# Routed experts' down projection: second half of the weights from one fp32 product to three fp32r products

**Trace summary.** The page is one execution under the profiler, slowest core; times in us unless marked ns, Lnnn a source line. Parts: engine busy times, 40 slices in busy tenths (PEclk is TensorE's granted clock), DMA queues, the critical chain, the costliest instruction groups (busy, mean ns, idle before and its releaser), DMA issues.

```text
span 2462.5 us, 41094 instructions
## 1 busy us (share of the span) xinstructions
PE 2314.9 (94%) x10680; PEld 1748.9 (71%) x10681; DVE 1436.3 (58%) x2219; ACT 1311.4 (53%) x2086; POOL 494.3 (20%) x484
## 2 busy tenths in 40 slices
PE   6899999999999998998998998999999999999993
PEld 6777888997777777884464676777777776776772
DVE  6567411104555553164266576787777877777775
ACT  5158411115666664100241476777777776776774
POOL 0000000000000000000010244444444443444442
PEclk8999999999999999999999999999999999999997
DMA  7111122210111112765050699979899899899996
GB/s 270 39 47 48 52 68 69 82 39 18 44 52 44 35 43 103 268 211 183 0 202 10 215 299 379 328 190 281 246 301 339 251 303 321 257 303 365 291 294 202
DMA packets 175275, 436.69 MB, mean 177 GB/s; under 512 B 11825, under 2 KB 100042, under 8 KB 157530
## 3 DMA queue, kind: packets, MB, share of 16 engines
q1 hardware_dynamic: 134842, 277.42, 30.5%
q0 software_dynamic: 40144, 158.12, 23.2%
q10 hardware_dynamic: 208, 0.07, 0.0%
HBM read 356.63 MB, written 79.46 MB: 177 GB/s over the span
## 4 chain that ended last, share of the span: by engine, by line
PE 73%; DMA 9%; DVE 5%; issue 5%; ACTq 3%; ACT 3%; DVEq 1%; SPq 0%; POOLq 0%; POOL 0%
PE PS L761 17%; PE PS L762 16%; PE PS L763 16%; DMA W<-in_w_e_dram 6%; PE PS L1157 4%; PE PS L993 4%; PE PS L897 3%; PE PS L947 3%; PE PS L1130 2%; PE PS L1044 2%; ACTq L523 2%; DMA moe_sum_dram<-yo,sidx 2%; PE PS L925 1%; PE PS L1051 1%; PE PS L842 1%
## 5 line engine op out<-in xcount | busy, mean ns | idle before, releaser
L1851 DVE TENSOR_TENSOR W13l<-W,W13h 128x1024 fp32r<-128x1024 f32 x408 | 488.0, 1220 | 64.7 <-ACT W13h L1495 63.3
L1495 ACT ACTIVATE W13h<-W 128x1024 fp32r x404 | 415.2, 1054 | 52.8 <-DMA W<-in_w_e_dram 49.1
L761 PE MATMUL PS<-W13h,xTh 128*128 128x512 f32 x808 | 328.7, 407 | 31.8 <-DVE xTl L1851 29.9
L761 PE MATMUL PS<-hH,Wh 128*128 128x512 f32 x768 | 316.9, 413 | 6.8 <-DVE Wl L1626 6.7
L763 PE MATMUL PS<-W13h,xTl 128*128 128x512 f32 x808 | 320.7, 397 | 0.0
L762 PE MATMUL PS<-W13l,xTh 128*128 128x512 f32 x808 | 319.5, 395 | 0.0
L763 PE MATMUL PS<-hH,Wl 128*128 128x512 f32 x768 | 301.3, 392 | 0.0
L762 PE MATMUL PS<-hL,Wh 128*128 128x512 f32 x768 | 301.2, 392 | 0.0
L1626 DVE TENSOR_TENSOR Wl<-Wraw,Wh 128x1024 fp32r<-128x1024 f32 x64 | 78.1, 1223 | 241.9 <-ACT Wh L1214 241.6
L726 POOL DMA_INDIRECT moe_sum_dram<-yo,sidx x101 | 186.3, 1844 | 159.1 <-DMA moe_sum_dram<-yo,sidx 57.5
L1157 PE MATMUL PS<-W,hTf 128*128 x404 | 206.9, 593 | 0.0
(11 more groups left out here) (327 smaller groups left out, 4095.3 us busy)
## 6 DMA issues: line engine op xcount, KB each, us to landing
W<-in_w_e_dram SPq DMA_DIRECT2D x192, 1024.0 KB, 9.2
Wraw<-in_w_in_dram SPq DMA_DIRECT2D x56, 512.0 KB, 3.7
AW<-in_w_ada_dram POOLq DMA_DIRECT2D x8, 2048.0 KB, 13.4
AW<-in_w_ada_dram SPq DMA_DIRECT2D x8, 1024.0 KB, 19.6
XS<-in_x_dram SPq DMA_DIRECT2D x4, 1024.0 KB, 8.3
Wraw<-in_w_proj_rnn_dram SPq DMA_DIRECT2D x8, 512.0 KB, 3.5
gated_dram<-gateT POOLq DMA_DIRECT2D x8, 512.0 KB, 3.5
heads_hi_dram<-oTh POOLq DMA_DIRECT2D x8, 512.0 KB, 2.9
```

What stands on the lines that cost most here:

```text
L761: pe.matmul(dst, lh, rh, start=first, stop=False)
L1495: act.activation(W13h[:, b, :, 2 * c:2 * c + 2, :], W13[:, ds(par, 1), :, 2 * c:2 * c + 2, :].rearrange("p o w k n -> p (o w) k n"), ACT.C ...
L1851: dve.tensor_tensor(out_, whole, exact.bitcast(fp32), ALU.subtract).then_inc(s, 1)
```

**Old kernel.**

| what | value |
|---|---|
| time, median of 3 runs | 2459.64 us (2459.36 to 2460.05) |
| the profiled execution's own time | 2464.14 us |
| its span | 2462.5 us |
| busy over the span: TensorE, VectorE, ScalarE, GpSimd | 94%, 58%, 53%, 20% |
| mean granted TensorE clock | 0.976 |
| plain fp32 down products (line 1157), 404 records | 206.9 us |
| traffic | 436.69 MB, mean 177 GB/s |

**Reference program.**

```python
def body(acc, blk):
    tok, wt, e = blk
    xb = x_pad[tok]                                        # (128, 1024)
    hb = jax.nn.silu(xb @ w1_e[e]) * (xb @ w3_e[e])        # (128, 256)
    yb = (hb @ w2_e[e]) * wt[:, None].astype(xb.dtype)     # (128, 1024)
    return acc.at[tok].add(yb.astype(acc.dtype)), None
```

**Change tried.** Both halves of the down matrix now go through the three-term form: ScalarE rounds two pieces of 128x1024 instead of one, VectorE forms two rests instead of one, and the hidden block is rounded whole in one instruction of 128x256 instead of two of 128x128. TensorE makes six fp32r products per output half, where it made three and one in fp32. The loaded down matrix is released once its rests are formed, no longer after its products. ScalarE rounds three quarters of the up matrices straight behind the gate and the rows, and one quarter ahead; before it rounded one behind and three ahead. VectorE's order follows. The last pair of rounds of each loop is written out behind it. The gathers from the third block on carry a bounds check, by which rows of padding slots are not fetched. Some small tiles change their addresses.

```diff
-        W2h = at("W2h", TMP, [P, D], f32r)
-        W2l = at("W2l", TMP + 8, [P, D], f32r)
+        W2h = at("W2h", TMP, [P, FT, D], f32r)
+        W2l = [at("W2l0", TMP + 8, [P, D], f32r), at("W2l1", 198, [P, D], f32r)]
...
-        hTh = at("hTh", TMP + 42.5, [P, P], f32r)
-        hTf = at("hTf", TMP + 42.5 + .5, [P, P])
+        hTh = at("hTh", TMP + 42.5, [P, FT, P], f32r)
+        hTl = at("hTl", TMP + 43.5, [P, FT, P], f32r)
...
-                hold(sp, s_w2l, last)
-                hold(sp, ro["dn"], last + 1)
+                hold(sp, s_w2l, FT * last)
                 expert_down(e + 2, b)
...
-            def gather(g, b):
+            def gather(g, b, first=False):
                 lq(pool.tensor_copy(idxb[:, b:b + 1], tokT[:, ds(g, 1)]))
-                pool.indirect_dma_start(xg[:, b, :], None, h2d, bass.IndirectOffsetOnAxis(idxb[:, b:b + 1], 0))\
+                skip = {} if first else dict(bounds_check=T - 1, oob_is_err=False)
+                pool.indirect_dma_start(xg[:, b, :], None, h2d, bass.IndirectOffsetOnAxis(idxb[:, b:b + 1], 0), **skip)\
                     .then_inc(s_rows_gathered[b], 16)
...
-            with pool.Fori(0, np_) as i:
+            with pool.Fori(0, np1) as i:
...
+            add(2 * np1, 0, 32 * np1 + 32)
+            add(2 * np1 + 1, 1, 32 * np1 + 48)
+            add(2 * np1 + 2, 0, 32 * np1 + 64)
...
             def block_down(g):
-                par = expert_raw(pe, g)
                 hold(pe, s_hl, g + 1)
-                hold(pe, s_w2l, g + 1)
+                hold(pe, s_w2l, FT * g + FT)
                 hold(pe, ro["ya"], g + 1)
                 for half in range(2):
                     n = slice(half * HALF, (half + 1) * HALF)
-                    split(PS[:, 4 + half, :], hTh[:, :], hTl[:, :], W2h[:, n], W2l[:, n], True, False)
-                    last = pe.matmul(PS[:, 4 + half, :], hTf[:, :],
-                                     W2[:, ds(par, 1), 1, n].rearrange("p o n -> p (o n)"), start=False, stop=True)
+                    for f in range(FT):
+                        last = split(PS[:, 4 + half, :], hTh[:, f, :], hTl[:, f, :], W2h[:, f, n], W2l[f][:, n],
+                                     f == 0, f == FT - 1)
                 last.then_inc(ro["dn"], 1)
...
-            with pe.Fori(0, np_) as i:
+            with pe.Fori(0, np1) as i:
                 for j in range(2):
                     g = 2 * i + j + 1
                     turn_block(g - 1)
                     block_up(g, 1 - j)
                     turn_rows(g + 1, j, 16 * i + 32)
                     block_down(g - 1)
-            turn_block(2 * np_)
-            block_down(2 * np_)
+            for j in range(2):
+                g = 2 * np1 + j + 1
+                turn_block(g - 1)
+                block_up(g, 1 - j)
+                if j == 0:
+                    turn_rows(g + 1, j, 16 * np1 + 32)
+                block_down(g - 1)
+            turn_block(2 * np1 + 2)
+            block_down(2 * np1 + 2)
...
-                act.activation(W2h[:, :], W2[:, ds(par, 1), 0, :].rearrange("p o n -> p (o n)"), ACT.Copy)\
-                    .then_inc(s_w2h, 1)
+                for f in range(FT):
+                    act.activation(W2h[:, f, :], W2[:, ds(par, 1), f, :].rearrange("p o n -> p (o n)"), ACT.Copy)\
+                        .then_inc(s_w2h, 1)
...
             def hidden_exact(g):
                 hold(act, ro["hT"], g + 1)
-                act.activation(hTf[:, :], PS[:, 6, P:2 * P], ACT.Copy).then_inc(s_hh, 1)
-                act.activation(hTh[:, :], PS[:, 6, 0:P], ACT.Copy).then_inc(s_hh, 1)
+                act.activation(hTh[:, :, :].rearrange("p f n -> p (f n)"), PS[:, 6, 0:FE], ACT.Copy).then_inc(s_hh, 1)
...
+            def round_(g, b, more=True, after=True):
+                down = regs(g)
+                here = expert_raw(act, g + 1) if more else None
+                up_ = regs(g + 2) if more and after else None
+                gate_block(g, b)
+                if more:
+                    rows_exact(g + 1)
+                    up_exact((here, None), 1 - b, [1, 2, 3])
+                hidden_exact(g)
+                down_exact(down, g)
+                outputs(g - 1, 1 - b, 16 * g)
+                if up_ is not None:
+                    up_exact(up_, b, [0], g + 1)
             up_exact(regs(1), 1, range(4))
             gate_block(0, 0)
-            def tail(g, b, more=True):
-                down, here = regs(g), expert_raw(act, g + 1)
-                up_ = regs(g + 2) if more else None
...
-                gate_block(g, b)
-                rows_exact(g + 1)
-                up_exact((here, None), 1 - b, [3])
-                hidden_exact(g)
-                down_exact(down, g)
-                if more:
-                    up_exact(up_, b, [0], g + 1)
-                outputs(g - 1, 1 - b, 16 * g)
-                if more:
-                    up_exact(up_, b, [1, 2])
             rows_exact(1)
             hidden_exact(0)
             down_exact(regs(0), 0)
-            up_exact(regs(2), 0, range(3), 1)
+            up_exact(regs(2), 0, [0], 1)
             for b in range(2):
                 act.wait_ge(s_shared_stored[b], 16 * TT // 2)
             with act.Fori(0, np1) as i:
                 for j in range(2):
-                    tail(2 * i + j + 1, 1 - j)
-            tail(2 * np1 + 1, 1)
-            tail(2 * np1 + 2, 0, more=False)
+                    round_(2 * i + j + 1, 1 - j)
+            round_(2 * np1 + 1, 1, after=False)
+            round_(2 * np1 + 2, 0, more=False)
             outputs(2 * np1 + 2, 0, 32 * np1 + 48)
...
             def down_rest(par, g):
-                hold(dve, s_w2h, g + 1)
-                rest(W2l[:, :], W2[:, ds(par, 1), 0, :].rearrange("p o n -> p (o n)"), W2h[:, :], s_w2l)
+                for f in range(FT):
+                    hold(dve, s_w2h, FT * g + f + 1)
+                    rest(W2l[f][:, :], W2[:, ds(par, 1), f, :].rearrange("p o n -> p (o n)"), W2h[:, f, :], s_w2l)
...
             def hidden_rest(g):
-                hold(dve, s_hh, 2 * g + 2)
-                rest(hTl[:, :], PS[:, 6, 0:P], hTh[:, :], s_hl)
+                hold(dve, s_hh, g + 1)
+                rest(hTl[:, :, :].rearrange("p f n -> p (f n)"), PS[:, 6, 0:FE],
+                     hTh[:, :, :].rearrange("p f n -> p (f n)"), s_hl)
+            def round_(g, j, more=True):
+                down = expert_raw(dve, g - 1)
+                hidden_rest(g - 1)
+                down_rest(down, g - 1)
+                if more:
+                    up_ = expert_raw(dve, g + 1)
+                    up_rest(up_, g + 1, j, [0])
+                hidden_block(g, 1 - j)
+                if more:
+                    rows_rest(g + 1, j)
+                    up_rest(up_, g + 1, j, [1, 2, 3])
             up_rest(expert_raw(dve, 1), 1, 1, range(4))
             hidden_block(0, 0)
             rows_rest(1, 1)
-            with dve.Fori(0, np_) as i:
+            with dve.Fori(0, np1) as i:
                 for j in range(2):
-                    g = 2 * i + j + 1
-                    down, up_ = expert_raw(dve, g - 1), expert_raw(dve, g + 1)
-                    hidden_rest(g - 1)
-                    down_rest(down, g - 1)
-                    up_rest(up_, g + 1, j, range(2))
-                    hidden_block(g, 1 - j)
-                    rows_rest(g + 1, j)
-                    up_rest(up_, g + 1, j, range(2, 4))
-            hidden_rest(2 * np_)
-            down_rest(expert_raw(dve, 2 * np_), 2 * np_)
+                    round_(2 * i + j + 1, j)
+            round_(2 * np1 + 1, 0)
+            round_(2 * np1 + 2, 1, more=False)
+            hidden_rest(2 * np1 + 2)
+            down_rest(expert_raw(dve, 2 * np1 + 2), 2 * np1 + 2)
```

More of the change, by code:

```diff
@@ L197, in layer @@
         small_at[0] = int((CON + 2) * 256)
+        tokT = small("tokT", P + 8, i32)
+        toff = small("toff", 1)
+        wcol = small("wcol", 2)
+        pendi = small("pendi", NE + 8, i32)
+        idxb = small("idxb", 2, i32)
+        sidx = small("sidx", 2, i32)
+        tbrow = small("tbrow", 4 * P, i32, parts=1)
+        assert small_at[0] / 256 <= CON + 6
         tri = small("tri", P)
-        tokT = small("tokT", P + 8, i32)
         ebias = at("ebias", TMP + 44.5, [P, NE])
@@ L203, in layer @@
         io129 = small("io129", P)
-        toff = small("toff", 1)
         tokc = small("tokc", TT)
@@ L218, in layer @@
         cnti = small("cnti", NE, i32)
-        wcol = small("wcol", 2)
         posab = small("posab", NE)
@@ L227, in layer @@
         tbf = small("tbf", 4)
-        pendi = small("pendi", NE + 8, i32)
         npf = small("npf", 1)
[L230 to L234, removed]
+        assert small_at[0] / 256 <= CON + 10
         PS = ctx.enter_context(nc.psum_tensor("PS", [P, 8, HALF], fp32))
@@ L634, in _ @@
             for b in range(2):
-                hold(sp, s_rows_gathered[b], 16 * pairs_n + 32)
+                hold(sp, s_rows_gathered[b], 16 * pairs_n + 16)
```

(14 more changed lines are left out.)

**Estimate beforehand.** TensorE was taken to set the routed blocks' pace, then VectorE at about 9.7 us per block; of 34 us saved some 20 stay, less 3 us lost at the loads, about -17 us: 2443 us, range 2424 to 2468 us.

**Outcome.** New time over old: 1.0058, so slower.

The changed kernel takes 2470.51 us (median of 5 runs, 2467.53 to 2482.65) against 2459.36 us before on the same chips: a ratio of 1.0058, 95% interval [1.0035, 1.0082]. It is slower by 0.6%, where 0.7% faster was forecast. The profiled execution took 2482.65 us itself, the longest of the five and 12 us over their median, and spans 2480.7 us.

The account below looks back on a forecast made before the run.

Parts of the forecast that it names:

- TensorE saves 0.34 us per block: Routed blocks, down products: three fp32r products replace one fp32 per output half, saving 34 us over 101 blocks if TensorE limits.
- VectorE comes to 9.2 to 9.6 us per block and ScalarE to 8.5 us: Routed blocks: VectorE's rests and rows owed TensorE hold the block at about 9.7 us, leaving some 20 of 34 us.
- the later release and the rows not fetched are even: Stretches waiting for weights: later-freed up buffers and unfetched padding rows cancel; 3 us of gain lost to faster blocks.
- The 43 us of waits for weights: Kernel before: ScalarE waits 43.2 us in 21 waits for weights; there the block was said to follow the DMA queues.
- The way to the other side: Routed blocks: nearly full VectorE and ScalarE exchange waits, 10.1 us per block, 0.2 us more, ending at 2480 us; slower 0.20.

**Why the prediction was wrong.**

The main cause of the 0.6% loss is that the new order, three quarters of the up matrices' rounding and rests behind the gate and one ahead, lengthens the weights' loop. (The gate is ScalarE's silu of a block's up product.) Up weights lie in two buffers; a buffer is free when VectorE has formed the last rest of its expert's last block, then the load of the expert after the next is issued into it, lands, is rounded by ScalarE, and two blocks on (for experts of one block) the last rest frees the buffer again. At the median that takes 22.0 us before, more than two blocks at TensorE's pace (twice 9.68 us), so these blocks follow the loop. The change put three rests behind the gate where two had stood, and lengthened gate to last rest from 5.21 to 6.35 us; the loop grew to 22.5 us. Two runs show that the order costs more than the products win. The new order alone, with the old products, took 2508 us (2.0% slower than before). The changed kernel with both engines' old orders took 2453.1 us, 0.44% or 11 us faster than before, so by the ratios the new order costs it 25 us; with ScalarE's old order alone it still took 2470.3 us, so 21 of the 25 us came with VectorE's. The traces place the loss: of 100 blocks traced, the 37 whose weights went round the loop in two blocks took 24 us longer in all than before, the 63 others 11 us less, and VectorE's old order took 17 us off the 37 and 0.6 us off the others. VectorE's order alone was not put back in the changed kernel, since ScalarE then has only one piece ready; its 21 us are measured beside ScalarE's old order.

Point by point:

- *TensorE saves 0.34 us per block, 34 us in all, if it stays the limit.* The size was right: the shortest blocks went from 9.68 to 9.33 us, and three fp32r products took 0.68 us where the fp32 one took 0.86 us. The condition held only in part of the blocks: over the whole routed part of the kernel before a block took 10.3 us, not the 9.9 us of the stretch that the sum went by.
- *VectorE comes to 9.2 to 9.6 us per block and ScalarE to 8.5 us, which leaves 20 of the 34 us.* Measured at 1600 to 1800 us they are 180.58/20.1 = 9.0 us and 166.56/20.1 = 8.3 us. With seven eighths of the w3 loads left out, so that the loop is slack, the new form took 2404.3 us against the old form's 2422.7 us: 18 us won, close to what this step says. Its reason, VectorE holding the blocks that TensorE paces, is not borne out: cutting most of VectorE's second rest in the changed kernel gave 14 us, but in its trace the 63 blocks off the loop took 610.8 us against 611.5 us, and the gain lies in the 37 on it. What keeps those 63 blocks at half of the products' saving (11 of 22 us) stays open.
- *Where ScalarE waits for weights the block follows the queues; the later release and the rows not fetched are even, with 3 us lost.* This is the step that failed. It saw that the buffers come free later and priced it at nothing against the rows not fetched. From 18 us won with a slack loop to 11 us lost is about 30 us, not 3, and putting both old orders back, with the rows still not fetched, gave 25 us of it. "Even" set a saving of bytes (22 MB fewer gathered) against a latency inside a loop; the bytes did not shorten the loads that the loop waits for (issue to first piece 11.2 us before, 11.5 us after), while gate to last rest grew by 1.14 us at each turn. The 43 us of waits for weights were also the wrong measure of the stake: only 5.5 us of them are left in the changed kernel, and ScalarE's idle time stands ahead of the gate instead, 98 us without a releaser against 28 us before.
- *The way to the other side: VectorE and ScalarE, both nearly full, hand each other their waits, 10.1 us per block.* It gave a time (2480 us) nearer to the measured one than the forecast did, but by luck, since its mechanism is not the one that acts. The new order made the old products 49 us slower with both engines well below full.

ScalarE's seven register reads at the head of each round (buffer and load counts for its waits) are a part of the loop that neither order avoids: in no block from 1450 us on, before or after the change, did the gate start less than 4.2 us after the first read. Moved behind three queued pieces they left 0.96 us between the weights' first piece and the gate, and the changed kernel took 2448.5 us, 0.5% faster than before; moved behind a single piece, in the kernel before, they cost 1.1%. Holding the load of the next down matrix back until the down products were done, as before the change, gave 1.0057 of the time before, no other than without.

The Trainium skill, page "Perfetto Trace Analysis", section "Sequencer-only Instruction (DRAIN, etc)", says that the profile shows only the execution of such an instruction, and that the sequencer is ready for the next one after it. This trace agrees: in the changed kernel ScalarE stood idle 3.75 us ahead of a gate with no releaser named, and the records of the register instructions fill that time one behind the other, none overlapping, at 0.6 us for each read with its arithmetic. The same page of the Trainium skill, section "Optimization Strategy", advises, for kernels with several regimes, to look at the gaps of the engine within the regime of interest. This trace bears it out: the stretch from 1600 to 1800 us, on which the forecast's sum rested, goes mostly at TensorE's pace, while 16 of 101 blocks before and 20 of 100 after took over 11 us.

What stays open: why the new order costs 49 us with the old products and some 25 us with the new ones. The loop's medians differ by 0.6 us between the two, most of it from issue to first piece, and no run took that apart. Nor did any run fetch the padding rows again in the changed kernel, so what leaving them out is worth in time is not known.

**What to carry to other kernels.**

Where a buffer's release, its load and its use form a loop longer than the work it overlaps, put every piece of work and every register read inside the loop into the sum, and order each engine so that what frees the buffer comes early; engine busy time did not show this loop. Before crediting a saving on the busiest engine, look for blocks whose period is above that engine's pace and ask which loop sets them. Reads of registers for coming waits belong behind several microseconds of queued work (behind three pieces they gave 27 us, behind one they cost 1.1%), not between a late wait and the instruction that others wait for.

**What the runs showed of the hardware.**

- A register read from SBUF on ScalarE's queue took 0.28 us, with its arithmetic 0.6 us; with seven in a row the next activation started 4.2 us or more after the first, up to 3.8 us of it idle, and the profile names no releaser for that time.
- Leaving out the fetch of padding rows took 22 MB off the gathers' queue (158.1 to 135.9 MB), and the DMA share of 1600 to 1800 us fell from 0.83 to 0.77, yet an up load took no less time from issue to the first piece's rounding.
- One fp32 product of 128x512 occupied TensorE for 0.86 us and an fp32r one for 0.23 us at full clock, so three fp32r products are 0.18 us cheaper than the one they replace.
